# A four-layer float32 transformer-like kernel: another order of the setup loads and copies

**Trace summary.** The page is one execution under the profiler, slowest core; times in us unless marked ns, Lnnn a source line. Parts: engine busy times, 40 slices in busy tenths (PEclk is TensorE's granted clock), DMA queues, the critical chain, the costliest instruction groups (busy, mean ns, idle before and its releaser), DMA issues.

```text
span 3834.5 us, 44550 instructions
## 1 busy us (share of the span) xinstructions
PE 3626.7 (95%) x15582; PEld 2825.3 (74%) x15582; DVE 1837.1 (48%) x2258; ACT 1006.4 (26%) x1320; POOL 1406.6 (37%) x581
## 2 busy tenths in 40 slices
PE   3999999999998999999999999898899999889997
PEld 2888865778887888875678888664688876467886
DVE  3542224754424542323665422747473554749163
ACT  1222223322222322222422222333221133332111
POOL 1444432334443444432234444321254441214442
PEclk7999999999999999999999999888999998899998
DMA  3332321223332332231223323211133231113331
GB/s 95 105 98 94 99 66 50 72 83 98 98 99 84 99 98 94 90 86 44 65 79 104 98 94 99 75 32 31 50 104 99 94 87 43 36 45 88 99 94 66
DMA packets 473853, 309.74 MB, mean 81 GB/s; under 512 B 16809, under 2 KB 432531, under 8 KB 473715
## 3 DMA queue, kind: packets, MB, share of 16 engines
q1 hardware_dynamic: 470236, 305.10, 26.8%
q10 hardware_dynamic: 3479, 2.79, 0.5%
HBM read 304.18 MB, written 3.67 MB: 80 GB/s over the span
## 4 chain that ended last, share of the span: by engine, by line
issue 65%; POOL 25%; PE 9%; POOLq 1%; DVE 0%; ACT 0%; DVEq 0%
POOL wl L433 25%; PE bank L451 2%; PE bank L455 2%; PE bank L456 2%; PE bank L474 1%; PE bank L470 1%; PE bank L476 1%; POOLq L432 0%; POOLq L430 0%; PE bank L477 0%; DVE y_sb L2026 0%; DVE var L1455 0%; DVE var L1435 0%; DVE out_tok L2032 0%; PE mb L488 0%
## 5 line engine op out<-in xcount | busy, mean ns | idle before, releaser
L433 POOL TENSOR_TENSOR wl<-raw,wh 128x1024 fp32r<-128x1024 f32 x576 | 1406.2, 2444 | 2379.4 <-ACT wh L1105 2379.1
L1105 ACT ACTIVATE wh<-raw 128x1024 fp32r<-128x1024 f32 x576 | 607.4, 1056 | 1597.7 <-PE bank L470 793.6
L470 PE MATMUL bank<-xh,wh 128*128 128x512 f32 x2528 | 996.0, 394 | 3.5 <-DVE xl L1429 3.5
L474 PE MATMUL bank<-xl,wh 128*128 128x512 f32 x2528 | 990.6, 392 | 0.0
L476 PE MATMUL bank<-xh,wl 128*128 128x512 f32 x2212 | 867.7, 392 | 0.0
L470 PEld LDWEIGHTS bank<-xh,wh 128*128 128x128 f32 x2528 | 478.9, 189 | 119.0 <-issue 17.8
L474 PEld LDWEIGHTS bank<-xl,wh 128*128 128x128 f32 x2528 | 479.0, 189 | 99.4
L476 PEld LDWEIGHTS bank<-xh,wl 128*128 128x128 f32 x2212 | 418.9, 189 | 88.9
L451 PE MATMUL bank<-hh,wh 128*128 128x512 f32 (+1 forms) x1216 | 473.0, 389 | 0.0
L455 PE MATMUL bank<-hl,wh 128*128 128x512 f32 (+1 forms) x1216 | 473.0, 389 | 0.0
L456 PE MATMUL bank<-hh,wl 128*128 128x512 f32 (+1 forms) x1216 | 473.0, 389 | 0.0
(11 more groups left out here) (358 smaller groups left out, 3418.2 us busy)
## 6 DMA issues: line engine op xcount, KB each, us to landing
raw<-in_ffn_wi_dram SPq DMA_DIRECT2D x176, 512.0 KB, 3.7
raw<-in_mlp_w_dram SPq DMA_DIRECT2D x128, 512.0 KB, 3.7
raw<-in_w_in_dram SPq DMA_DIRECT2D x102, 512.0 KB, 3.6
raw<-in_ffn_wo_dram SPq DMA_DIRECT2D x88, 512.0 KB, 3.5
raw<-in_w_out_dram SPq DMA_DIRECT2D x32, 512.0 KB, 3.7
raw<-in_w_ple_gate_dram SPq DMA_DIRECT2D x16, 512.0 KB, 3.4
raw<-in_w_a_dram SPq DMA_DIRECT2D x8, 512.0 KB, 3.4
raw<-in_w_b_dram SPq DMA_DIRECT2D x8, 512.0 KB, 3.4
```

The costliest lines, as they stand in the source:

```text
L433: gp.tensor_tensor(wl[j][:], raw[j % RAW_SLOTS][:], wh[j][:].bitcast(F32), ALU.subtract)\
L470: first = pe.matmul(out[0:width, :], h[:, c:c + width], rh[:, k, :], start=k == 0, stop=False)
L474: pe.matmul(out[0:width, :], h[:, c:c + width], rl[:, k, :], start=False, stop=False)
L1105: act.activation(wh[n % SPLIT_SLOTS][:], raw[n % RAW_SLOTS][:], ACT.Copy).then_inc(s.hi_ready, 1)
```

**Timings so far.**

- median of three runs: 3832.15 us
- the profiled execution's own time: 3836.32 us
- its span: 3834.5 us
- TensorE (PE) busy: 3626.7 us, 95%
- VectorE, ScalarE, GpSimd busy: 48%, 26%, 37%
- mean granted TensorE clock: 0.966 of full speed
- rounding of a slab on ScalarE (L1105), mean: 1056 ns
- low part of a slab on GpSimd (L433), mean: 2444 ns
- a 512 KB slab, issue to landing: 3.4 to 3.7 us
- first table load of ScalarE: 1.28 us
- issue of a small load, when nothing holds it: 0.28 to 0.43 us
- core's 16 DMA engines, 20 to 40 us: busy share 0.45 to 0.50, 54 to 68 GB/s

**Computes.**

```python
def first_block(x, p, ...):
    for i in range(DEPTH):
        x = x + 0.5 * swiglu_ffn(rmsnorm(x, ffn1_norm[i]), ffn1_wi[i], ffn1_wo[i])
        u = rmsnorm(x, mix_norm[i])
        z = u @ w_in[i]
        mq, mk, mv, mo, mi, mf, sq, sk, sv, ga, gb = jnp.split(z, offsets, axis=-1)
        hA = mlstm_chunkwise(mq, mk, mv, mi + b_igate[i], mf + b_fgate[i])
        yA = (jax.nn.sigmoid(mo) * rmsnorm(hA, ml_out_norm[i])) @ w_a[i]
        yB = swa_sink_attention(sq, sk, sv, q_norm[i], k_norm[i], sinks[i], rel_bias) @ w_b[i]
        x = x + (jax.nn.sigmoid(ga) * yA + jax.nn.sigmoid(gb) * yB) @ w_out[i]
        x = x + 0.5 * swiglu_ffn(rmsnorm(x, ffn2_norm[i]), ffn2_wi[i], ffn2_wo[i])
        x = x + jax.nn.sigmoid(rmsnorm(x, ple_norm[i]) @ w_ple_gate[i]) * (p[i] @ w_ple[i])
    return x

def second_block(x, ...):
    for l in range(DEPTH):
        uv, z, xbc, dt_raw, c_q, c_kv, k_rope = split_cols(rmsnorm_2(x, norm_mix_g[l]) @ w_in[l])
        mix = jnp.concatenate([gmlp_mixer(...), ssd_mixer(...), mla_mixer(...)], axis=-1)
        x = x + mix @ w_out[l]
        x = x + squared_relu_mlp(rmsnorm_2(x, norm_mlp_g[l]), mlp_w1[l], mlp_w2[l])
    return rmsnorm_2(x, final_norm_g)
```

**Modification.** Setup is put in another order. Of the constants only the identity is loaded first, x comes in four pieces with a semaphore each, and the first FFN's gain rows are loaded and turned first. All eight transposed tiles of x have their own PSUM banks, ScalarE copies them out, with the rounding of the first three slabs between the copies, and VectorE makes the gain products. The Toeplitz rows are produced 16 times over by the matmul (a ones row and a row of the one-hot table add the mask), so that the write to DRAM starts from 128 partitions instead of 8; it is issued after ScalarE's first squares. The bias tile is now loaded in each layer behind the first FFN's weights on the sync queue, as are the gate columns, gate biases and sinks; the second block loads its small parameters per layer in the same way. In all norms with a gain, VectorE makes the last two gain products ahead of the second sum of squares; ahead of the first norm of a layer ScalarE rounds one slab before its second squares, not after. ScalarE's loop over the first two layers is unrolled. The new `pad` row stands in the one-hot table.

```diff
@@ -185,10 +180,11 @@
-        onehot = at_kb("onehot", 19, [32, TOEP])
-        pad = at_kb("pad", 21, [SW_H, TOEP])
-        rel = at_kb("rel", 23, [32, SW_H])
-        toep = at_kb("toep", 24, [SW_H, TOEP])
+        onehot = at_kb("onehot", 19, [33, TOEP])
+        rel = at_kb("rel", 21, [33, SW_H])
+        rel_wide = at_kb("rel_wide", 22, [33, SW_H, TOEP_REP])
+        toep = place("toep", [P, TOEP], offset=bias_at)
...
@@ -319,8 +316,9 @@
-            sp.dma_start(const[:], a["const_pack"]).then_inc(s.setup_const, 16)
-            sp.dma_start(x_tok[:], a["x"].rearrange("b (t p) d -> p (b t) d", p=P)).then_inc(s.setup_x, 16)
+            sp.dma_start(ident, a["const_pack"][:, C_IDENT:C_IDENT + P]).then_inc(s.setup_first, 16)
+            for t in range(NT):
+                sp.dma_start(x_tok[:, t, :], a["x"][0, t * P:(t + 1) * P, :]).then_inc(x_landed[t], 16)
...
@@ -338,11 +336,20 @@
             with sp.Fori(0, 2) as L:
-                need = sp.lower_val(L + 1)
-                with nc.allow_non_contiguous_dma("eight columns"):
+                ffn(L, a["ffn1_wi"], a["ffn1_wo"], S_FFN1)
+                sp.wait_ge(s.toep_out, 16)
+                need = sp.lower_val(tiles_out(Block1, L, T_FFN1 + 43))
+                sp.dma_start(bias[:], bass.AP(scratch.tensor, P - 1, [[TOEP - 1, P], [P * TOEP, SW_H], [1, 2 * P]]))\
+                  .wait_op(s.tile_evacuated, need, "sem-ge").then_inc(s.toep_in, 16)
+                with nc.allow_non_contiguous_dma("eight columns and parameters of a few bytes"):
+                    need = sp.lower_val(L + 1)
                     sp.dma_start(gate_raw[:], cols(a["w_in"], L, GATE_COL, 8)).wait_op(s.gate_split, need, "sem-ge")\
                       .then_inc(s.gate_landed, 16)
-                ffn(L, a["ffn1_wi"], a["ffn1_wo"], S_FFN1)
+                    for c, name in ((0, "b_igate"), (1, "b_fgate")):
+                        sp.dma_start(b_gate_now[:, c:c + 1], a[name][bass.ds(L, 1), :].rearrange("l h -> h l"))\
+                          .then_inc(s.small_landed, 16)
+                sp.dma_start(sinks_now[:], a["sinks"][bass.ds(L, 1), :].to_broadcast([P, SW_H])).then_inc(s.small_landed, 16)
                 with sp.Fori(0, 3) as i:
                     for u in range(4):
                         load(Block1, L, S_IN + u, as3(KT, P), cols(a["w_in"], L, u * P, P, i, 4 * P), i, 4)
...
@@ -385,6 +390,16 @@
+                        sp.dma_start(bs_now[:], a["gmlp_b_s_2"][bass.ds(L, 1)].rearrange("l h t -> (l h) t"))\
+                          .then_inc(s.small_landed, 16)
+                        with nc.allow_non_contiguous_dma("parameters of a few bytes"):
+                            for c, name in ((0, "ssd_dt_bias_2"), (1, "ssd_a_log_2")):
+                                sp.dma_start(dt_now[:, c:c + 1], a[name][bass.ds(L, 1), :].rearrange("l h -> h l"))\
+                                  .then_inc(s.small_landed, 16)
+                            for half in range(2):
+                                skip = a["ssd_d_2"][bass.ds(L, 1), :].rearrange("l (i two) -> l two i", two=2)[:, half, :]
+                                sp.dma_start(d_skip_now[half * 64:half * 64 + 64], skip.to_broadcast([64, 3]))\
+                                  .then_inc(s.small_landed, 16)
...
@@ -517,26 +532,30 @@
                 return pe.matmul(out, in_, const[0:k, C_IDENT:C_IDENT + k], start=True, stop=True)
-            pe.wait_ge(s.setup_rel, 3 * 16)
-            pe.matmul(B7[0:SW_H, 0:TOEP], rel[:], onehot[:], start=True, stop=True).then_inc(s.rel_psum, 1)
-            pe.wait_ge(s.setup_const, 16)
-            pe.wait_ge(s.consts_ready, 1)
-            pe.wait_ge(s.setup_x, 16)
-            for j in range(KT):
-                if j == 3:
-                    pe.wait_ge(s.toep_row, 1)
-                if j >= 4:
-                    pe.wait_ge(s.setup_copied, j - 3)
-                for t in range(NT):
-                    last = turn(mb[:, j % 4, t * P:(t + 1) * P], x_tok[:, t, j * P:(j + 1) * P])
-                last.then_inc(s.setup_t, 1)
-            pe.wait_ge(s.setup_small, 16 * N_SMALL)
-            pe.wait_ge(s.setup_copied, 6)
+            x_banks = [b[:] for b in bank] + [B4, B5, B6, B7]
+            pe.wait_ge(s.setup_first, 2 * 16)
+            turn(B7[:, 0:KT], rows1[R_FFN1:R_FFN1 + KT, 0, :], KT).then_inc(s.setup_t, 1)
+            for t in range(NT):
+                pe.wait_ge(x_landed[t], 16)
+                for j in range(KT):
+                    if t == 0 and j == KT - 1:
+                        pe.wait_ge(s.setup_read, 1)
+                    last = turn(x_banks[j][:, t * P:(t + 1) * P], x_tok[:, t, j * P:(j + 1) * P])
+            last.then_inc(s.setup_t, 1)
+            pe.wait_ge(s.setup_rows, 16 * N_ROWS)
+            pe.wait_ge(s.setup_copied, X_ORDER.index(4) + 1)
             for l in range(2):
                 turn(B4[:, l * R1:(l + 1) * R1], rows1[:, l, :], R1)
-                turn(B5[:, l * R2:(l + 1) * R2], rows2[:, l, :], R2)
-            turn(B5[:, 2 * R2:2 * R2 + KT], rows3[:], KT).then_inc(s.setup_t, 1)
+                turn(B4[:, 2 * R1 + l * R2:2 * R1 + (l + 1) * R2], rows2[:, l, :], R2)
+            turn(B4[:, 2 * R1 + 2 * R2:2 * R1 + 2 * R2 + KT], rows3[:], KT).then_inc(s.setup_t, 1)
+            pe.wait_ge(s.setup_read, 2)
+            pe.wait_ge(s.setup_copied, X_ORDER.index(5) + 1)
+            pe.matmul(B5[:, 0:TOEP], rel_wide[:].rearrange("k h r -> k (h r)"), onehot[:], start=True, stop=True)\
+              .then_inc(s.rel_psum, 1)
+            pe.wait_ge(s.consts_ready, 1)
+            pe.wait_ge(s.setup_copied, 6)
             def ffn(L, k, n, t, wh_count):
...
@@ -575,6 +594,7 @@
+                pe.wait_ge(s.setup_const, 2 * 16)
...
@@ -1107,7 +1126,8 @@
-                    round_hi(B, L, n + k + AHEAD, i, step)
+                    if n + k + AHEAD < B.slabs:
+                        round_hi(B, L, n + k + AHEAD, i, step)
...
@@ -1119,8 +1139,10 @@
             def norm(B, L, k, n):
+                if k == 0 and n is not None:
+                    ahead(B, L, n, 1)
                 square_half(B, L, k, 1)
-                if n is not None:
+                if k and n is not None:
                     ahead(B, L, n, 1)
                 act.wait_ge(s.inv_var, norm_no(B, L, k))
                 act.activation(rstd[:], var[:], ACT.Sqrt).then_inc(s.rstd_ready, 1)
...
@@ -1241,51 +1263,57 @@
                     act.wait_ge(s.tile_evacuated, tiles_out(Block1, L, T_PLE + j))
                     act.activation(gate_sg[:, j, :], gate_sg[:, j, :], ACT.Sigmoid).then_inc(s.sg_done, 1)
                     if j >= 4:
-                        round_hi(Block1, L, S_PLE + j + AHEAD)
+                        ahead(Block1, L, S_PLE + j, 1)
                 square_half(Block1, L, Block1.norms, 0)
-            for dst, name in ((rel, "rel_bias"), (onehot, "onehot"), (pad, "pad")):
-                act.dma_start(dst[:], a[name]).then_inc(s.setup_rel, 16)
-            act.wait_ge(s.toep_row, 1)
-            act.dma_start(scratch, toep[:, None, :].to_broadcast([SW_H, P, TOEP]))\
-               .then_inc(s.toep_out, 16)
-            for dst, r0, n, name in ((rows1, R_FFN1, 8, "ffn1_norm"), (rows1, R_MIX, 8, "mix_norm"),
+            act.dma_start(rows1[R_FFN1:R_FFN1 + KT, :, :], a["ffn1_norm"].rearrange("l (r c) -> r l c", c=P))\
+               .then_inc(s.setup_first, 16)
+            for dst, r0, n, name in ((rows1, R_MIX, 8, "mix_norm"),
                                      (rows1, R_FFN2, 8, "ffn2_norm"), (rows1, R_PLE, 8, "ple_norm"),
                                      (rows2, Q_MIX, 8, "norm_mix_g_2"), (rows2, Q_MLP, 8, "norm_mlp_g_2"),
                                      (rows2, Q_CQ, 3, "mla_q_norm_g_2"), (rows2, Q_CKV, 2, "mla_kv_norm_g_2"),
                                      (rows2, Q_SSD, 3, "ssd_norm_g_2"), (rows2, Q_GV, 2, "gmlp_v_norm_g_2"),
                                      (rows2, Q_CB, 5, "ssd_conv_b_2")):
-                act.dma_start(dst[r0:r0 + n, :, :], a[name].rearrange("l (r c) -> r l c", c=P)).then_inc(s.setup_small, 16)
+                act.dma_start(dst[r0:r0 + n, :, :], a[name].rearrange("l (r c) -> r l c", c=P)).then_inc(s.setup_rows, 16)
             act.dma_start(rows1[R_MLOUT:R_MLOUT + ML_H, :, :], a["ml_out_norm"].rearrange("l h c -> h l c"))\
-               .then_inc(s.setup_small, 16)
+               .then_inc(s.setup_rows, 16)
             for r0, name in ((R_QN, "q_norm"), (R_KN, "k_norm")):
                 for half in range(2):
                     act.dma_start(rows1[r0:r0 + 1, :, half * 64:half * 64 + 64], a[name].rearrange("(o l) c -> o l c", o=1))\
-                       .then_inc(s.setup_small, 16)
+                       .then_inc(s.setup_rows, 16)
             act.dma_start(rows2[Q_CW:Q_CW + 20, :, :], a["ssd_conv_w_2"].rearrange("l k (r c) -> (k r) l c", c=P))\
-               .then_inc(s.setup_small, 16)
```

(120 more changed lines are left out.)

**Predicted.** TensorE bounds the whole span (95% busy), but a chain of loads bounds the first 69.8 us, where the change acts. Sum: 3832 - 50 (earlier start) + 4 (given back) = 3786 us, range 3778 to 3799.

**Outcome.** Change in run time: -0.34%.

| | before | after |
|---|---|---|
| median | 3834.97 us (9 runs) | 3820.93 us (9 runs) |
| ratio, 95% interval | | 0.9966 [0.9956, 0.9976] |
| span of the profiled execution | 3834.5 us | 3819.1 us |
| TensorE busy | 3626.7 us | 3641.2 us |
| mean granted TensorE clock | 0.966 | 0.967 |

What follows compares the result with a forecast made beforehand.

Steps and rivals of the forecast that it cites:

- the new order in the norms is free: Later norms: gain products 6 and 7 (2.4 us) ahead of the sum cost about nothing, as VectorE still waited 1.36 us.
- strongest way to a slower time: Later sums and per-layer loads stall TensorE about 5 us in each of 12 norms, giving some 3845 us; slower 0.03.
- the first product: Setup: TensorE's first product starts at about 19 to 20 us instead of 69.81 us, some 50 us earlier.
- what the start gives back: First units: sums of squares behind copies, a third rounding and slab 3 delay the second half, about 3 to 4 us.
- loads inside the layers and the Toeplitz write hide: Per-layer bias load and Toeplitz write beside the FFN's loads (3.7 us each, DMA share 0.36) should hide behind buffered slabs.

**Why the prediction was wrong.**

**The step that failed: that the new order in the norms is free.** In each norm with a gain, the change puts the gain products 6 and 7 ahead of the second sum of squares on VectorE. That sum feeds the matmul with ones on TensorE (the ones matmul). The prediction took the later sum for free, because VectorE still idled 1.36 us behind it in the trace of before. It cost 28 us: with gain products 6 and 7 put back behind the second sum of squares, and all else of the change kept, the kernel took 3793.14 us instead of 3820.93 us; with only this order put into the kernel before, that one took 3869.19 us instead of 3833.16 us. This is the main cause of the miss: the setup won about 40 us, and the order of the gain products and the sum in the norms gave most of it back. The prediction's strongest way to a slower time has this cause in it (later sums that stall TensorE), together with the loads inside the layers, at 5 us in each of 12 norms, and it gave slower a chance of 0.03. The waits at the 11 middle norms were 0.9 to 2.6 us, and none was for such a load.

- The slack was read at the wrong end. VectorE's idle time ahead of its next step includes the time in which it waits for the ones matmul, that runs after the sum. What counts is the distance from the sum's end (440.82 us) to the ones matmul's start (443.57 us), 2.75 us at the norm behind the first FFN. VectorE filled it before with products 6 and 7 (440.74 to 443.27 us).
- The move was priced at 2.4 us, the two products' own time. By that price it would still have fitted into 2.75 us, so at this norm the price is what failed. It took 4.5 us, as the low part of product 6 took 2.80 us instead of 0.75 us: it now falls beside GpSimd's split of a slab (2.40 us), which started 0.15 us earlier, and it ended 0.55 us behind it. In the old order the reduction lies beside that split, at 3.86 us. With three products ahead of the sum the third one again took 2.80 us, and TensorE waited 0.42 us at a norm where 1.2 us of added work would have fitted.
- One norm was taken for all. The held product stands at eight of the 11 middle norms, with 13.1 us of the waits. At the other three (the fifth, ninth and eleventh, each the first of a layer) nothing was held; the slack before was 1.29, 2.34 and 1.25 us there, less than the 2.4 us of the move, and the waits were 0.89, 1.37 and 2.56 us. At these three norms the change also has ScalarE round one slab ahead of its second squares and not behind them. With the old order on VectorE the sum was ready 0.06 us ahead of the ones matmul at the ninth and TensorE waited 0.24 us at the eleventh, so a part of these waits can come from ScalarE's order; how large it is was not separated.
- The Trainium skill has this as a rule. On the page "SBUF — State Buffer", section "Who interferes with whom", it states that a VectorE instruction with two inputs in SBUF contends with a GpSimd instruction that reads SBUF, that whichever issues first gets the shared ports for its whole length, and that a reduction doesn't contend on trn2. The traces agree. In the changed kernel 22 of the 100 low parts of gain products (inputs x and its high part) started while GpSimd split a slab; each took 2.40 to 2.92 us and ended about 0.55 us behind the split. In the kernel before it was 16 of 100, at 2.72 to 2.92 us, and the other 84 took 0.75 us. Three reductions of the kernel before started during a split and took 3.68 to 3.91 us, where those without any split beside them took 3.62 to 3.82 us.

**What the waits don't hold.** Windows from the first to the last norm, before and after (length, busy time of TensorE's matmuls, weight loads, VectorE, ScalarE and GpSimd, granted clock, DMA share, GB/s):

```profile
83.63:3811.79 3728.16, 3596.14 (x15457) 2800.98 (x15455) 1797.27 (x2203) 994.24 (x1310) 1396.13 (x572) 0.97 0.27 80
```

```profile
39.77:3796.42 3756.65, 3608.63 (x15457) 2805.57 (x15457) 1815.18 (x2191) 993.36 (x1309) 1397.06 (x572) 0.97 0.27 80
```

The changed kernel loses 28.5 us here. The waits at the 11 norms between make up 17.9 us, and TensorE waits 1.9 us less elsewhere. The other 12.5 us are busy time: the same 15457 matmuls took longer. Part of it is at the waits: at the norm with a wait of 1.56 us the two ones matmuls take 1.13 us instead of 1.02 us. Most of it goes with the granted clock. Between these two norms TensorE worked at the lower of its two levels (0.5 of full speed, 1.2 GHz) for 186 us after and 165 us before, which costs about 10 us more (an estimate: half of the difference). With the old order put back these were 169 us, and with the new order in the kernel before 188 us, so most of the slower clock comes and goes with the order. About 3 us of the 10 follow the first norm, where TensorE had waited 3.83 us:

```profile
38.90:45.80 6.90, 6.03 (x12) 4.12 (x13) 4.59 (x4) 0.00 (x0) 0.00 (x0) 0.51 0.00 0
```

The kernel before ran at a clock of 1.00 behind this norm.

**The step that held: the first product.** It was forecast some 50 us earlier, at 19 to 20 us; it came at 17.23 us, 52.6 us earlier. Before, the small parameters stood behind the Toeplitz write on one queue, whose next issue was held 11.72 us, and TensorE waited 42.7 us for the last of them.

**The step that was mis-sized: what the start gives back.** Forecast were 3 to 4 us; the lead at the first ones matmul was 43.9 us, so 8.7 us were given back. 3.83 us are the wait for the first sum, and 3.3 us of waits for the gain products of x lie ahead of it. About 1.5 us are the clock (an estimate from the time that TensorE worked at 0.5): it stood at 0.5 until 28.7 us, 11.5 us from the first product, and before until 75.8 us, 6.0 us from the first product. These products took 2.88 us and 2.6 us instead of 0.75 and 0.48 us beside GpSimd's splits of slabs 0 and 1 (14.27 to 19.39 us) and slab 2. From the timeline after:

```profile
14.27 5.12 POOL L448 TENSOR_TENSOR wl<-raw,wh 128x1024 fp32r<-128x1024 f32 x2 [13.33 <-ACT wh L1124]
14.29 2.88 DVE L1477 SCALAR_TENSOR_TENSOR xl<-x_sb,small,xh 128x512 fp32r<-128x512 f32 x1
...
17.10 2.58 DVE L1475 TENSOR_SCALAR xh<-x_sb,small 128x512 fp32r<-128x512 f32 x1
...
20.55 0.79 PE L466 MATMUL bank<-xh,wh 128*128 128x512 f32 x1 [1.68 <-DVE xl L1477]
```

The first matmuls run one channel tile at a time behind them, each waiting for the next low part. With products 6 and 7 behind the sum the lead at the first ones matmul was 47.4 us.

**Steps that held: loads inside the layers and the Toeplitz write hide.** TensorE never waited for the bias (1 MB, 6.4 us from issue to landing), gate or sink loads. With the old order in the norms and all new loads kept, the kernel's lead over the one before went from 47.4 us at the first norm to 44.3 us at the last. It fell by 2.7 us to the second norm, behind a first wait of 3.43 us, with a clock of 0.50 from 34.9 to 41.7 us, and by 2.2 us between the fourth and fifth. There TensorE waits 12.56 us for the last step of the first layer, the gate with `p`, instead of 10.58 us. In the changed kernel this wait is 12.54 us, and a low part of 2.78 us and a `tensor_scalar` of 2.56 us beside GpSimd's splits stand on VectorE ahead of it; in the kernel before the same products took 0.75 and 0.48 us. So the trace shows such a collision there and no load; which part of the change brought it about was not separated. The lead came back by 2.4 us between the eighth norm and the last, and the cause of that is open.

The ordering of the setup made the gain and not the width of the write: with the rows again written from 8 partitions, at the new place, the kernel took 3827.18 us, 6 us more than with 128 partitions.

**What to carry to other kernels.**

Slack ahead of a moved instruction is the distance from its result to the start of its consumer, read on the consumer's engine; an idle gap of the producer behind it is another thing. When two instructions are swapped, look at what the other engines run at the new time: a VectorE instruction that starts during one of GpSimd can cost that one's length on top (here 0.75 us became 2.80 us with two SBUF inputs, and 0.48 us became 2.6 us with one), where the reduction kept its time. Check it at every place that the edit touches, as the slack here was 1.25 to 2.9 us from norm to norm. And loads that the first stage waits for go ahead of any slow transfer on the same queue.

**What the hardware showed.**

- A VectorE product of 0.75 us (`scalar_tensor_tensor`, 128x512 float32, two SBUF inputs) took 2.80 us when it started 0.15 us behind a GpSimd subtraction of 2.40 us. Beside such a subtraction a reduction took 3.86 us, against 3.62 to 3.82 us with none beside it. Five `tensor_scalar` instructions of the changed kernel, with one tile in SBUF as input and 0.48 us alone, started during a split; they took 2.56 to 2.64 us and ended about 0.28 us behind it.
- The write of 1.5 MB to DRAM from 128 partitions landed in 5.8 us; from 8 partitions it kept a DMA share of about 0.5 for some 30 us (0.46 in the window from 40 to 50 us, where no slab was loaded). The Trainium skill's page "DMA: Bandwidth & Descriptors", section "Why a DMA increments its semaphore by 16 and not by 1", states that the number of engines is the largest up to 16 that divides the slowest dimension of both sides. With 8 that is 8 of 16, and the trace's share of 0.46 agrees.
- The granted clock stayed at 1.00 behind the waits of 1.55 us in the first block. Behind the wait of 3.83 us at the first norm, where TensorE had also waited twice for some 1.7 us in the 21 us before, it was 0.51 from 38.9 to 45.8 us.
